# Seven block products for the up-projection, and the down-projection as a stage of its own

### What is the reference?

```python
def conv_ffn(h, conv_prev, w_up, conv_w, conv_b, w_down):
    up = h @ w_up                                    # (T, 1024) x (1024, 8192)
    t = up.shape[1]
    ext = jnp.concatenate([conv_prev.astype(up.dtype), up], axis=1)
    acc = conv_b + ext[:, 0:t] * conv_w[0]
    for j in range(1, CONV_W):                       # CONV_W = 3
        acc = acc + ext[:, j:j + t] * conv_w[j]
    a, b = jnp.split(acc, 2, axis=-1)
    out = (jax.nn.gelu(a) * b) @ w_down              # (T, 4096) x (4096, 1024)
    return out, ext[:, -(CONV_W - 1):]
...
x = x + rmsnorm(merged @ w_o, g_post_mix)
f, conv_new = conv_ffn(rmsnorm(x, g_pre_ffn), conv_prev, w_up, conv_w, conv_b, w_down)
x = x + rmsnorm(f, g_post_ffn)
```

### Which lines change?

The up-projection of a pair of tiles (gelu half and partner: 2 x 128 channels, by 1,024 of contraction, by 1,032 columns) is seen as a 2 x 2 block product and computed with seven block products instead of eight. Each has half of the contraction (4 slices of 128), half of the columns (two matmuls of 258), one block or sum of blocks of weights, and one block or sum of the input. The four sums of weights are made for each pair by GpSimd; the four sums of the input once, at the start of the FFN, by VectorE. Low parts of all seven weight operands move from GpSimd to VectorE. Partial results are copied from PSUM by ScalarE and added from PSUM by VectorE. The gated rows go to DRAM, and the down-projection runs after the last pair, reading them back; its arithmetic and tiles are as before, its VectorE additions too. `phase_out` also keeps the unsplit input (`x32`), no longer starts the FFN's weights and third-tiles, and a barrier follows it.

```diff
 def phase_out
+                act.activation(g.x32[:, :, t0:t0 + n], yb[:, :, 0:n], ACT.Copy).then_inc(raw_done, 1)
                 act.activation(g.xT_h[:, :, t0:t0 + n], yb[:, :, 0:n], ACT.Copy).then_inc(hi_done, 1)
...
-            g.ffn.first_third(pe, g, 0, 0)
             turn(6)
-            g.ffn.first_third(pe, g, 1, 0)
             turn(7)
-            g.ffn.first_third(pe, g, 0, 1)
             turn(8)
             pe.wait_ge(z_done, 9)
-            g.ffn.first_third(pe, g, 1, 1)
...
 def build
         phase_out(nc, g)
+        nc.clear_and_free_semaphores(taken[:])
+        taken.clear()
+        nc.all_engine_barrier()
         phase_ffn(nc, g)
...
 def phase_ffn: bank of PSUM of each product, then GpSimd
+            return {0: 2 * e, 2: 2 * e, 4: 2 * e, 6: 2 * e, 1: 4, 3: 4, 5: 6}[o]
...
+            def add_parts(j, e):
+                pool.wait_ge(w_in[e], j * 16 + (32 - 16 * e))
+                if after(j, 1):
+                    pool.wait_ge(w_lo, j * 7 - 2)
...
+                pool.tensor_tensor(sums[:, 0, :], a21, a22, ALU.add).then_inc(summed, 1)
+                pool.wait_ge(summed, j * 4 + 1)
+                pool.tensor_tensor(sums[:, 1, :], sums[:, 0, :], a11, ALU.subtract).then_inc(summed, 1)
+                pool.wait_ge(summed, j * 4 + 2)
+                pool.tensor_tensor(sums[:, 2, :], a12, sums[:, 1, :], ALU.subtract).then_inc(summed, 1)
+                pool.tensor_tensor(sums[:, 3, :], a11, a21, ALU.subtract).then_inc(summed, 1)
...
ScalarE
+            def pair(j, e, more=True):
+                act.wait_ge(prod_done, j * 7 + 1)
+                if after(j, 1):
+                    act.wait_ge(conv, j * 2 - 1)
+                    act.wait_ge(kept_cols, j * 2)
+                act.activation(upv[0][:, :, 0, :], chunks(0, e), ACT.Copy).then_inc(cp, 1)
+                if more:
+                    high(j + 1, 0, 1 - e)
+                act.wait_ge(prod_done, j * 7 + 2)
+                if after(j, 1):
+                    act.wait_ge(conv, j * 2)
+                act.activation(upv[1][:, :, 1, :], chunks(1, e), ACT.Copy).then_inc(cp, 1)
+                if more:
+                    high(j + 1, 1, 1 - e)
+                act.wait_ge(prod_done, j * 7 + 3)
+                act.activation(upv[0][:, :, 1, :], chunks(2, e), ACT.Copy).then_inc(cp, 1)
+                if more:
+                    for o in range(2, 6):
+                        high(j + 1, o, 1 - e)
...
+                act.wait_ge(cadd, j * 3 + 3)
...
+                first_tap(j, 0)
...
+                act.wait_ge(prod_done, j * 7 + 7)
+                act.activation(upv[1][:, :, 0, :], chunks(6, e), ACT.Copy).then_inc(cp, 1)
...
+                first_tap(j, 1)
+                act.wait_ge(conv, j * 2 + 1)
                 act.activation(acc[:, 0, :], acc[:, 0, :], ACT.Gelu_apprx_tanh).then_inc(gelu, 1)
+                if more:
+                    high(j + 1, 6, 1 - e)
...
VectorE (finish: taps of the partner half, then the gate's product)
+            def pair(j, e, more=True):
+                if after(j, 1):
+                    finish(j - 1)
+                    low(j, 6, e)
+                if more:
+                    low(j + 1, 0, 1 - e)
+                    low(j + 1, 1, 1 - e)
+                combine(j, 3, e, 0, 1, 3)
+                if more:
+                    low(j + 1, 2, 1 - e)
+                    low(j + 1, 3, 1 - e)
+                combine(j, 4, e, 1, 1, 2)
+                if more:
+                    low(j + 1, 4, 1 - e)
+                combine(j, 5, e, 0, 0, 1)
+                if more:
+                    low(j + 1, 5, 1 - e)
...
+                taps(j, 0)
...
TensorE
+            def product(j, o, e):
+                pe.wait_ge(w_lo, j * 7 + (o + 1))
+                xh, xl = operand(o, xhv, thv), operand(o, xlv, tlv)
+                b = bank(o, e)
+                for c in range(2):
+                    for k in range(4):
+                        ks = slice(k * P, (k + 1) * P)
+                        for n, (w, x) in enumerate(((wh, xh), (wh, xl), (wl, xh))):
+                            mm = pe.matmul(ps[:, b + c, 0:HB], w[:, o, ks], x[:, k, c, :],
...
+                product(j, 1, e)
+                pe.wait_ge(cp, j * 4 + 1)
...
+                product(j, 2, e)
+                pe.wait_ge(cp, j * 4 + 2)
+                product(j, 3, e)
+                pe.wait_ge(cp, j * 4 + 3)
...
+                product(j, 4, e)
+                if after(j, 1):
+                    pe.wait_ge(cadd, j * 3)
+                product(j, 5, e)
+                pe.wait_ge(cadd, j * 3 + 2)
...
+                product(j, 6, e)
```

More of the change, by code:

```diff
@@ L2016 @@
 FT = 2 * FF // P
-NG2 = FF // P // 2
+NPAIR = FF // P
+NDOWN = NPAIR // 2
+HB = T // 4
 class MergeWeights:
@@ new lines, in phase_ffn @@
+        W = 4 * P
+        R1 = 2 * KD * T * 4
+        R2 = R1 + KD * T * 4
+        R3 = R2 + 2 * 3 * 4 * 2 * HB * 4
+        up, acc = at("up", R1, [P, 2, 2 + T]), at("acc", R1 + 8288, [P, 2, T])
+        keep, kept = at("keep", R1 + 16544, [P, 10, FT]), at("kept", R1 + 19104, [FT, 10, P])
+        gst = at("gst", R1 + 24224, [P, 2, T])
+        th, tl = (at(n, R2 + i * 3 * 4 * 2 * HB * 4, [P, 3, 4, 2 * HB], F32R) for i, n in enumerate(("th", "tl")))
+        wst = at("wst", R3, [P, 2, 2, 2 * W])
@@ new lines, in phase_ffn @@
+        sums = at("sums", R3 + 32 * W, [P, 4, W])
+        wh, wl = (at(n, R3 + 48 * W + i * 28 * W, [P, 7, W], F32R) for i, n in enumerate(("wh", "wl")))
+        R4 = R3 + 104 * W
+        ss, var, std, rstd = (at(n, R4 + 64 * i, [P, 9]) for i, n in enumerate(("ss", "var", "std", "rstd")))
+        gcol, ones = at("gcol", R4 + 256, [P, KD]), at("ones", R4 + 320, [P, 1])
+        fT = at("fT", 0, [P, KD, T])
+        gh, gl = (at(n, KD * T * 4 + i * 16 * T, [P, 2, 2, T], F32R) for i, n in enumerate(("gh", "gl")))
@@ L2453, in phase_ffn, with part, columns @@
         block = ctx.enter_context(nc.Block())
-        def job(it, q):
-            return it * 6 + (q - 2)
-        NJOB = 4 + 6 * (NG2 - 1) + 2
         up_v = g.w_up.rearrange("(k p) n -> p k n", p=P)
         down_v = g.w_down.rearrange("(k p) n -> p k n", p=P)
+        LASTP = NPAIR - 1
+        def part(o, e):
+            if o in (0, 5):
+                return wst[:, e, 0, (o // 5) * W:(o // 5 + 1) * W]
+            return wst[:, e, 1, W:2 * W] if o == 6 else sums[:, o - 1, :]
+        def columns(j, r):
+            return bass.ds(j * P + r * FF, P)
@@ L2464, in tile_cols, with channel, bank, chunks @@
+        def channel(j, r):
+            return bass.ds(j + r * (FT // 2), 1)
         def tile_cols(i):
             return psf[0:TILES[i][1], (i % 3) * D:(i % 3 + 1) * D]
-        def up_cols(it, q):
-            return it * (2 * P) + ((q % 2) * FF + (q // 2) * P)
+        def bank(o, e):
+            return {0: 2 * e, 2: 2 * e, 4: 2 * e, 6: 2 * e, 1: 4, 3: 4, 5: 6}[o]
+        def chunks(o, e):
+            b = bank(o, e)
+            return ps[:, b:b + 2, 0:HB]
+        def after(j, n):
+            return not isinstance(j, int) or j >= n
@@ L2484, in _, with load @@
-            for q in range(6):
-                load(job(1, q), q % 2, 1, q)
-            with sp.Fori(0, (NG2 - 2) // 2) as j:
-                for e in range(2):
[L2488 to L2491, removed]
+            def load(j, e):
+                if after(j, 2):
+                    sp.wait_ge(w_lo, j * 7 - 7)
+                for r in range(2):
+                    sp.dma_start(wst[:, e, r, :].rearrange("p (k n) -> p k n", k=KD),
+                                 up_v[:, :, columns(j, r)]).then_inc(w_in[e], 16)
@@ new lines, in store, with load_down, load_prod @@
+            def store(j):
+                sp.wait_ge(gprod, j + 1)
+                sp.dma_start(g.d_prod[bass.ds(j, 1), :, :].rearrange("a p t -> p (a t)"), acc[:, 0, :]).then_inc(g_out, 16)
+            def load_down(d, h):
+                if after(d, 2):
+                    sp.wait_ge(d_lo, d - 1)
+                k = d // 2 if isinstance(d, int) else None
+                sp.dma_start(dwst[:, h, :, :], down_v[:, 2 * k:2 * k + 2, h * W:(h + 1) * W]).then_inc(d_in[h], 16)
+            def load_prod(m, r):
+                if m >= 2:
+                    sp.wait_ge(g_lo, m - 1)
+                sp.wait_ge(g_out, 16 * (m + 1))
+                sp.dma_start(gst[:, r, :], g.d_prod[m, :, :]).then_inc(g_in[r], 16)
@@ new lines, in _ @@
+            load(0, 0)
+            load(1, 1)
+            load(2, 0)
+            store(0)
+            load(3, 1)
+            with sp.Fori(0, (NPAIR - 4) // 2) as j:
+                for e in range(2):
+                    store(j * 2 + (1 + e))
+                    load(j * 2 + (4 + e), e)
+            for j in range(NPAIR - 3, NPAIR - 1):
+                store(j)
+            sp.wait_ge(w_lo, 7 * NPAIR)
+            load_down(0, 0)
+            load_prod(0, 0)
+            load_prod(1, 1)
@@ L2492, in _ @@
+            load_down(1, 1)
+            store(LASTP)
```

(256 more changed lines are left out.)

236 lines of the change are left out of this document (70 added, 166 removed).

### What does the profiler show before the change?

One profiled execution on the slowest core, in us unless ns is written; L12 is line 12 of the kernel. 1 busy time (PEld: TensorE's weight loads), 2 busy tenths in 40 slices (PEclk: granted clock), 3 DMA queues, 4 the chain that ended last, 5 costly groups with the idle time before them and its releaser, 6 DMA issues.

```text
span 2154.2 us, 33006 instructions
## 1 busy us (share of the span) xinstructions
PE 2035.4 (94%) x12939; PEld 1898.7 (88%) x12939; DVE 1267.7 (59%) x2061; ACT 709.0 (33%) x1034; POOL 550.2 (26%) x423
## 2 busy tenths in 40 slices
PE   5999999999889889899999999999999999999997
PEld 4969889889856669778999999999999999999996
DVE  5789899899377654337454435535454445534455
ACT  4343333322256521134423222322222222322223
POOL 0224333122243431210222212222222222222220
PEclk9999999999889999999999999999999999999998
DMA  5202222332130145333111111111111111111123
GB/s 152 65 30 75 77 85 76 95 112 80 57 103 2 42 153 169 117 119 108 40 49 50 41 49 50 50 40 49 40 50 49 40 50 50 40 49 42 48 89 115
DMA packets 177314, 150.59 MB, mean 70 GB/s; under 512 B 29594, under 2 KB 150842, under 8 KB 177026
## 3 DMA queue, kind: packets, MB, share of 16 engines
q1 hardware_dynamic: 176522, 146.30, 22.1%
q0 software_dynamic: 640, 2.10, 0.3%
HBM read 119.50 MB, written 27.95 MB: 68 GB/s over the span
## 4 chain that ended last, share of the span: by engine, by line
PE 45%; DVE 4%; issue 2%; DMA 1%; DVEq 0%; SPq 0%
PE ps L58 44%; DVE f_acc L2649 1%; DVE f_acc L2658 1%; DVE g_fT L2681 1%; DVE f_acc L2650 1%; DMA f_x<-d_x 0%; DMA out_y_prompt<-f_x 0%; PE ps L2794 0%; PE ps L2786 0%; DVE f_acc L2689 0%; DVE g_fT L2679 0%; DVE f_acc L2665 0%; DVE f_x L2734 0%; DVEq L2427 0%; SPq L2506 0%
## 5 line engine op out<-in xcount | busy, mean ns | idle before, releaser
L58 PE MATMUL ps<-g_xT_h,f_wh 128*128 128x344 f32 x1536 | 492.4, 321 | 6.4 <-issue 6.1
L58 PE MATMUL ps<-g_xT_l,f_wh 128*128 128x344 f32 x1536 | 490.7, 319 | 0.0
L58 PE MATMUL ps<-g_xT_h,f_wl 128*128 128x344 f32 x1536 | 490.6, 319 | 0.0
L2518 POOL TENSOR_TENSOR f_wl<-f_wst,f_wh 128x1024 fp32r<-128x1024 f32 x94 | 244.6, 2602 | 392.8 <-ACT f_wh L2564 392.8
L58 PEld LDWEIGHTS ps<-g_xT_h,f_wh 128*128 128x128 f32 x1536 | 288.5, 188 | 8.7 <-issue 8.3
L58 PEld LDWEIGHTS ps<-g_xT_h,f_wl 128*128 128x128 f32 x1536 | 288.7, 188 | 0.0
L58 PEld LDWEIGHTS ps<-g_xT_l,f_wh 128*128 128x128 f32 x1536 | 288.5, 188 | 0.0
L1092 PE MATMUL ps<-g_hT_h,j_wh 128*128 128x344 f32 (+1 forms) x840 | 285.5, 340 | 0.0
L1092 PE MATMUL ps<-g_hT_h,j_wl 128*128 128x344 f32 (+1 forms) x840 | 269.0, 320 | 0.0
L1092 PE MATMUL ps<-g_hT_l,j_wh 128*128 128x344 f32 (+1 forms) x840 | 269.0, 320 | 0.0
L2681 DVE TENSOR_TENSOR g_fT<-ps,g_fT 128x1032 f32<-128x1032 f32 x120 | 147.6, 1230 | 185.3 <-PE ps L58 185.3
(11 more groups left out here) (440 smaller groups left out, 3335.3 us busy)
## 6 DMA issues: line engine op xcount, KB each, us to landing
f_wst<-in_w_up SPq DMA_DIRECT2D x64, 512.0 KB, 4.0
j_wst<-in_w_in SPq DMA_DIRECT2D x34, 512.0 KB, 4.6
f_wst<-in_w_down SPq DMA_DIRECT2D x32, 512.0 KB, 3.6
d_gates<-j_ring SPq DMA_DIRECT2D x16, 516.0 KB, 3.0
m_gt<-d_gates SPq DMA_DIRECT2D x15, 516.0 KB, 4.1
a_k<-in_cache_k SPq DMA_DIRECT2D x16, 256.0 KB, 2.8
o_wst<-in_w_o SPq DMA_DIRECT2D x8, 512.0 KB, 3.6
o_x<-in_x_prompt SPq DMA_DIRECT2D x8, 512.0 KB, 4.5
```

What stands on the lines that cost most here:

```text
L58: mm = pe.matmul(ps[0:m, 3 * slot + c, 0:CH], w[:, k, 0:m], x[:, k, c * CH:(c + 1) * CH], start=(first and k == 0 and n == 0), stop=(last ...
L2518: pool.tensor_tensor(wl[:, s, :], wst[:, s, :], wh[:, s, :].bitcast(F32), ALU.subtract).then_inc(w_lo, 1)
```

### What were the times without the change?

| | |
|---|---|
| time, median of 3 runs (lowest to highest) | 2156.38 us (2155.54 to 2163.15) |
| span of the profiled execution | 2154.2 us |
| TensorE matmuls busy | 2035.4 us, 94%, 12,939 instructions |
| VectorE, ScalarE, GpSimd busy | 59%, 33%, 26% of the span |
| TensorE busy in 1086 to 1172 us (the FFN's loop) | 85.39 of 86 us, granted clock 1.00 |
| VectorE, ScalarE, GpSimd busy in that stretch | 41.79, 23.26, 20.72 of 86 us |
| TensorE idle before the FFN's matmuls, 1000 to 2000 us | 6.4 us (up), 6.6 us (down) |
| mean of one ScalarE instruction: tile out of PSUM, first tap, gelu | 1.03, 1.24, 1.05 us |

### Faster or slower?

The kernel needs nearly the same time, 0.28% more.

The changed kernel took 2164.02 us (median of 15 runs, 2160.74 to 2171.47), the kernel before 2159.32 us (15 runs, 2154.42 to 2164.25). The ratio is 1.0028, 95% interval 1.0016 to 1.0040: about 6 us slower (the two medians differ by 4.7).

A forecast was written before the change was run, and what follows sets the result against it. TensorE was taken to bound the FFN: 90 us saved by its columns, cut to 58 by the pair's loop; with about 17 us lost at start and seams, net 40 won, 2116 us, 8 in 10 between 2082 and 2166.

The forecast's parts named there:

- Cost of a matmul of 258 columns: In the up-projection: cost follows the columns, so 0.118 us per matmul, with no floor above that seen from changing weights.
- The pair's loop through the other engines: In the up-projection: add, taps, gelu, weight rounding, copy of product zero, then products; closes in about 19 us, pair put at 20.8.
- "The down-projection ... loses nothing if its loads run ahead": In the down-projection: it keeps its 2,304 matmuls, 362 us, and loses nothing if loads run ahead.
- The start of the FFN: Before the up-projection: sums and barrier some 14 us, early third-tiles no longer filling the last transposes 11, extra copies 1.
- The turn between the stages: Between up- and down-projection: the turn to the down stage costs about 4 us.
- Stalls of the kernel before that go: Between up and down tiles of the kernel before: some 13 us of stalls disappear.
- The danger named, a loop that sets a pair at 22.7 us: In the up-projection: that loop, or VectorE's seven more subtractions per pair, leaves no saving, 2173 us; slower given 0.12.

### Why was the prediction wrong?

The forecast was 2116 us, 40 us won, with a chance of 0.12 that the time would stay within 0.5% of the kernel before. The kernel became 6 us slower. **The main cause is that the down-projection, as a stage of its own, made TensorE wait for VectorE: VectorE ran the low parts of the next gated rows ahead of emptying the PSUM tiles that TensorE needed. With that order alone changed the kernel took 2130.65 us (0.9882 of the kernel before, against 1.0028): about 31 us.** Most of the rest of the miss lies in the start of the FFN, which cost 16 to 19 us more than forecast.

- **Cost of a matmul of 258 columns: right.** The step was read as proportional to the columns, 0.118 us; it measured 0.1196 us. Loading new weights for each of them was no floor. By TensorE alone the up-projection saves 32 x (144 x 0.157 - 168 x 0.1196) = 80 us, where 90 were forecast.
- **The pair's loop through the other engines: right, its size in part by luck.** 20.8 us was forecast for a pair, 20.88 measured. The chain was the one named: taps, gelu, one rounding, the copy of product zero, product two. Moving that rounding behind the copy brought the pair to 20.36 us and the kernel to 2147.56, 15 us less. The slowing of a tap beside GpSimd was there too: on VectorE the middle tap took 2.39 us where GpSimd's sums ran and 1.28 where they did not. Of the size, though, the terms given for the loop add up to 17.9 us, not to the 19 written, and with one stretched tap to 19.3; 20.8 was set above the sum without terms. What the sum lacked was a small copy ahead of the middle tap (0.59 us, 1412.87 to 1413.46) and the hand-overs between engines. So 32 pairs saved 32 x (22.6 - 20.88) = 55 us; 58 were forecast.
- **"The down-projection ... loses nothing if its loads run ahead": the step that failed.** The loads ran ahead, but for the first iteration, where ScalarE waited 9.2 us for the gated rows. What was not followed was the order of VectorE's own program across an iteration: first the two low parts, which wait for ScalarE, then eight evacuations. TensorE alternates between two PSUM tiles, so its third tile needs the first one emptied. It waited 1.4 us at 14 boundaries and 5.4 us in the first iteration, 25 us of idle time; an iteration took 24.36 us for 22.6 us of matmuls, and 22.69 once the two low parts came later in VectorE's order. The question asked of the stage was whether data arrives in time; the one left out was whether the engine that empties PSUM is free in time. The Trainium skill says, in "PSUM — Partial Sum Buffer", section "Engine vs sequencer instructions", that the queues of ScalarE, VectorE and GpSimd are strictly first in, first out; the trace agrees: the evacuation began at 1772.91, as the low parts ahead of it ended (1769.24 + 3.75 = 1772.99).
- **The start of the FFN: the items right, their sizes too small.** 14 us for sums and barrier, 11 for the third-tiles no longer filling idle time and 1 for copies were forecast. Leaving out the sums, with the taps' margin cleared first, won 15 us. Taking the early third-tiles out of the kernel before cost 16 us, since TensorE also fell to half clock. From the last transposes to the first FFN matmul the changed kernel needs 15.3 us (1024.33 to 1039.62), the kernel before without third-tiles 4.6 (1019.93 to 1024.51): 11 us for the barrier and for weights loaded only after it; no run takes the barrier out alone. That is 42 us for 26. The sums cost so much because ScalarE's first copy had to wait until they were finished, since the buffer that it writes lies on the unsplit input that the sums read, and some 4 us more because the clearing of that buffer's margin stood behind other sums on GpSimd.
- **The turn between the stages:** 4 us forecast, 7.4 measured.
- **Stalls of the kernel before that go: 13 forecast, about 26 by the trace.** From the last matmul of the stage before to the end of its FFN it took 1113 us (1009.95 to 2123.16) for 6,912 matmuls of 0.157 us, 1085 us, and 2 us of transposes. The forecast took the idle time of the profile for the loss, and idle time counts too little: in the down stage 1.4 us of it stood for 1.67 us.

Together, by the traces of the two kernels: that stretch grew from 1113 to 1121 us (1010.73 to 2131.65). The pairs give -55. Before the first FFN matmul lie 29 us (1010.73 to 1039.62), and the up stage takes 686 us for 32 pairs of 20.88, 668: 18 more, at the first pair. The turn costs 7, the down stage 37 (398.4 us for 362). The 28 us above the matmuls of the kernel before go. That is -55 + 29 + 18 + 7 + 37 - 28 = 8 us, as much as these two executions differ; over all runs it is 6. Less the 2 us of transposes that both kernels need, the start cost 45 us by this count, and 42 by the runs told above.

With the two orders on VectorE and ScalarE changed and nothing left out, the kernel took 2117.35 us, 39 less than before: the gain of seven products is real, and it was given back in two queues and at the seams. That this is almost the forecast time is luck: pairs of 20.36 us (14 better than forecast) and the old stalls (13 better) make up for the start (19 worse), the turn (3) and the down stage (4).

The danger named, a loop that sets a pair at 22.7 us, did not come about. The slower outcome came from the stage that the change seemed to leave as it was.

### What carries over to other kernels?

When work is moved into a stage of its own, list for each engine the order of its instructions in one steady iteration, and look for evacuations of PSUM that stand behind an instruction which waits for someone else; moving two subtractions behind the fourth and fifth evacuation was worth 31 us here. A stage that used to overlap with its neighbour also gave free filling and early loads: price the seam with the barrier, the first weights and a TensorE at its lower clock in it. Take the price of a wait from the step between matmuls or from the period of the loop, not from the idle time alone. And a saving in TensorE's columns is only paid out as far as the longest loop through the other engines lets it: half a microsecond of ScalarE in a pair cost 15 us over the kernel.

### What did the runs show of the hardware?

A matmul of 258 columns with new weights each time has a step of 0.1196 us, although a weight load is shown as lasting 0.19 us; the loads overlap one another's matmuls. The Trainium skill ("TensorE: Matmul & The Clock Gate", section "Back-to-back issue gap") gives N / 2.4 + 2.5 ns at the warm clock for the gap of a single matmul, and says that a stream with weight loads departs from it; by that formula an estimated 110 ns would come out for 258 columns. The step measured in this stream of float32r matmuls is 119.6 ns at a granted clock of 1.00, and the measurement decides.

Idle stretches of a few microseconds can cost more than their length. With waits of 7.4 and 5.4 us (the second until 1747.31) the mean granted clock was 0.66 from 1745 to 1755 us; it was 1.00 in that stretch when the second wait was taken away, in a run whose down stage began 2.7 us earlier. The 14 waits of 1.4 us show no such drop: from 1760 to 2130 us the granted clock was 1.00.

Taps that VectorE runs beside GpSimd's work take longer; no run takes that work away, so the cause is read from the overlap alone: in the kernel before, beside GpSimd's subtractions, the last tap (2.66 us mean, against 1.28 for the middle one), in the one after, beside its sums, the middle tap (2.39), while the last tap, which then runs alone, is back at 1.29.
